# A streaming encoder layer with gathered experts: two passes over the token tiles become three

## The diff under test

The passes become three: the first prompt tile alone, the sample tile alone, the last three prompt tiles. The order of the experts follows (`ORDER`). All 64 groups of the first two expert tiles lie in the second and third pass: 30 groups in the second, the other 34 in the third. The attention of the first prompt tile takes four heads at a time, that of the sample tile a pair of heads and four streams at a time. The cached keys and values no longer lie in the rows' buffers, which the gathers fill during the sample pass: they lie in parts of other tiles that are free then, keys in three slots, values in eight pieces. The gathers are unrolled in Python before and after; their list follows the new order. A third pass reads the 11 weight blocks a third time.

```diff
-PASSES = [[0, 1], [2, 3, 4]]
+PASSES = [[1], [0], [2, 3, 4]]
+FIRST, SAMPLE, REST = 0, 1, 2
+ORDER = [u for tiles in PASSES for u in tiles]
+SAMPLE_COST = {"att": 14, "attsum": 8, "ln": 8, "query": 3.5}
+IN_SAMPLE_PASS = 30
 def att_units(p):
-    return HEADS // 2 if p == 0 else HEADS
+    return {FIRST: HEADS // 4, SAMPLE: HEADS, REST: HEADS}[p]
...
-    peers = [(t, g) for t in (0, 1) for g in range(NGRP)]
+    peers = [(e, g) for e in (0, 1) for g in range(NGRP)]
...
         for h in range(att_units(p)):
-            if p == 0:
-                body += [("kturn", h, b) for b in range(DEC_B)]
+            if p == SAMPLE:
+                c, half = divmod(h, 2)
+                body += [("kturn", c, b) for b in range(4 * half, 4 * half + 4)]
...
-    start = items.index(("pickstep", 0, 1, 0, 0))
-    costs = [COST.get(it[0], 0) for it in items[start:]]
-    out, done, spent = items[:start], 0, 0
-    for it, cost in zip(items[start:], costs):
-        out.append(it)
-        spent += cost
-        want = int(len(peers) * spent / sum(costs) + 1e-6)
+    out, done = items[:starts[SAMPLE]], 0
+    for a, b, upto in ((starts[SAMPLE], starts[REST], IN_SAMPLE_PASS), (starts[REST], starts[-1], len(peers))):
+        stretch, before, spent = items[a:b], done, 0
+        total = sum(cost(it) for it in stretch)
+        for it in stretch:
+            out.append(it)
+            spent += cost(it)
+            want = before + int((upto - before) * spent / total + 1e-6)
...
-        vc = vflat.rearrange("p (s b h r d) -> p s b h r d", s=2, b=DEC_B, h=2, r=KR)
-        kTc = uflat[:, 0:4096].rearrange("p (b r k) -> p b r k", b=DEC_B, r=KR)
-        kc = tok_rows[:, :, :].rearrange("p a d -> p (a d)").rearrange(
-            "p (b r h d) -> p b r h d", b=DEC_B, h=2, r=KR)
+        KC_SLOTS = 3
+        kc = [kT[:, :, (2 + s) * P:(3 + s) * P] for s in range(KC_SLOTS)]
+        kTc = [f[:, DC * P + 512 * s:DC * P + 512 * (s + 1)] for f in (hflat, mflat) for s in range(DEC_B // 2)]
+        vc = [t.rearrange("p (h r d) -> p h r d", h=2, r=KR) for t in (
+            v_sb[:, 2, :], v_sb[:, 3, :], v_sb[:, 4, :], q_or_top[:, 1024:1536],
+            work[:, 640:1152], work[:, 1792:2304], work[:, 2944:3456], work[:, 3456:3968])]
...
-            for e in range(NT):
-                pool.wait_ge(pick_done, nth(("pick", slot_in_pass[e][0], e)))
+            for e, u in enumerate(ORDER):
+                pool.wait_ge(pick_done, nth(("pick", slot_in_pass[u][0], u)))
                 for g in range(NGRP):
                     gathers(g % 2, NGRP * e + g)
```

More of the change, by code:

```diff
@@ L51, with cost @@
         "pickstep": 4.5, "pick": 4.5}
+SAMPLE_COST = {"att": 14, "attsum": 8, "ln": 8, "query": 3.5}
+IN_SAMPLE_PASS = 30
+def cost(it):
+    if it[0] in SAMPLE_COST and it[1] == SAMPLE:
+        return SAMPLE_COST[it[0]]
+    return COST.get(it[0], 0)
 def att_units(p):
-    return HEADS // 2 if p == 0 else HEADS
+    return {FIRST: HEADS // 4, SAMPLE: HEADS, REST: HEADS}[p]
 def plan():
     items = [("setup",)]
-    peers = [(t, g) for t in (0, 1) for g in range(NGRP)]
+    peers = [(e, g) for e in (0, 1) for g in range(NGRP)]
+    starts = []
     for p, tiles in enumerate(PASSES):
         n0 = p * WPP
+        starts.append(len(items))
         if p == 0:
@@ L96, in plan @@
         items += [("out", p, u) for u in tiles] + [("wload", n0 + 8), ("outend", p), ("fence", "out", p)]
-        early = [("pickstep", p, u, 0, k) for u in (tiles[:1] if p == 0 else tiles)
-                 for k in range(PICK_STEPS)]
+        early = [("pickstep", p, u, 0, k) for u in tiles for k in range(PICK_STEPS)]
         for m in range(UNITS):
@@ L114, in plan @@
         for u in tiles:
-            if p == 0 and u != tiles[0]:
-                items += [("pickstep", p, u, 0, k) for k in range(PICK_STEPS)]
             items += [("pickstep", p, u, 1, k) for k in range(PICK_STEPS - 1)]
             items.append(("pick", p, u))
-            if u <= 1:
-                items.append(("peerload", u))
+            if ORDER.index(u) <= 1:
+                items.append(("peerload", ORDER.index(u)))
         items.append(("fence", "pick", p))
-    start = items.index(("pickstep", 0, 1, 0, 0))
-    costs = [COST.get(it[0], 0) for it in items[start:]]
-    out, done, spent = items[:start], 0, 0
-    for it, cost in zip(items[start:], costs):
-        out.append(it)
-        spent += cost
-        want = int(len(peers) * spent / sum(costs) + 1e-6)
[L131 to L138, removed]
+    starts.append(len(items))
+    out, done = items[:starts[SAMPLE]], 0
[6 more added lines that the diff above has]
+            want = before + int((upto - before) * spent / total + 1e-6)
+            for n in range(done, want):
+                if n:
+                    t, g = peers[n - 1]
+                    if g == 0 and t:
+                        out.append(("ysum", t - 1))
+                    out.append(("add", t, g))
+                out.append(("dots",) + peers[n])
+            done = want
     assert done == len(peers)
@@ L344, in trunk @@
         q_pairs_clear = sem("q_pairs_clear")
-        kc_in = [sem(f"kc_in{b}") for b in range(DEC_B)]
+        kc_in = [sem(f"kc_in{s}") for s in range(KC_SLOTS)]
         vc_in = [sem("vc_in0"), sem("vc_in1")]
@@ L436, in fence @@
             if stage == "stored":
-                for n in (last("out", p) - 1, last("out", p)):
-                    wait_stored(eng, x1_out, n)
-                    wait_stored(eng, h2_out, n)
+                wait_pass_stored(eng, p)
             if stage == "query":
@@ L449, in wait_stored, with wait_pass_stored @@
             eng.wait_ge(sems[(n - 1) % 2], 16 * ((n + 1) // 2))
+        def wait_pass_stored(eng, p):
+            for n in range(max(1, last("out", p) - 1), last("out", p) + 1):
+                wait_stored(eng, x1_out, n)
+                wait_stored(eng, h2_out, n)
         def x_tile(it):
@@ L473, in z_banks, with z_view, att_view @@
         def z_banks(p, h):
-            return 3 * (h % 2)
+            return (2 if p == SAMPLE else 3) * (h % 2)
+        def z_view(p, h):
+            if p == REST:
+                return bank(z_banks(p, h), 3).rearrange("p (a t) -> p a t", a=3)[:, :, 0:TMAX]
+            return bank(z_banks(p, h), 2)[:, 0:Z_COLS[p]]
+        def att_view(buf, p):
+            if p == REST:
+                return buf.rearrange("p (a t) -> p a t", a=3)
+            return buf[:, 0:Z_COLS[p]]
+        Z_COLS = {FIRST: 4 * P, SAMPLE: 5 * P}
         block = ctx.enter_context(nc.Block())
@@ L567, in store_proj, with load_keys, load_values @@
                         sp.dma_start(conv_prompt[0, 0], src[P - HIST:P, :]).then_inc(turn_out[n % 2], 16)
[L569 to L583, removed]
+            def load_keys(n):
+                c, b = divmod(n, DEC_B)
+                if n >= KC_SLOTS:
+                    sp.wait_ge(kturn_mm, n - KC_SLOTS + 1)
+                for h in range(2):
+                    sp.dma_start(kc[n % KC_SLOTS][:, :, HD * h:HD * h + HD],
+                                 cache_k[0, b, 2 * c + h].rearrange("(p r) d -> p r d", r=KR)
+                                 ).then_inc(kc_in[n % KC_SLOTS], 16)
+            def load_values(c, half):
+                if c >= 1:
+                    sp.wait_ge(att_o, unit(SAMPLE, 2 * (c - 1) + half))
+                for b in range(4 * half, 4 * half + 4):
+                    sp.dma_start(vc[b].rearrange("p h r d -> p h (r d)"),
+                                 cache_v[0, b, 2 * c:2 * c + 2].rearrange("h (p r) d -> p h (r d)", r=KR)
+                                 ).then_inc(vc_in[half], 16)
             def store_out(it):
@@ L592, in load_peer_rows @@
             def load_peer_rows(t):
+                u = ORDER[t]
                 if t >= 2:
@@ L595, in load_peer_rows @@
                     wait_stored(sp, y_out, t - 1)
[L596 to L603, removed]
+                wait_pass_stored(sp, slot_in_pass[u][0])
+                sp.dma_start(tok_rows[:, t % 2, :], h2_dram[u]).then_inc(rows_in[t % 2], 16)
+                sp.dma_start(tok_rows[:, 2 + t % 2, :], x1_dram[u]).then_inc(rows_in[t % 2], 16)
             def store_y(t):
                 sp.wait_ge(y_read, t + 1)
-                sp.dma_start(tile_of(y_prompt, y_sample, t), tok_rows[:, 2 + t % 2, :]).then_inc(y_out[t % 2], 16)
+                sp.dma_start(tile_of(y_prompt, y_sample, ORDER[t]), tok_rows[:, 2 + t % 2, :]).then_inc(y_out[t % 2], 16)
             for i, it in enumerate(items):
@@ L623, in _ @@
                     store_proj(it)
-                elif kind == "projend" and it[1] == 0:
-                    load_cache(0, "v")
-                    load_cache(1, "v")
                 elif kind == "kturn":
[L628 to L633, removed]
+                    n = nth(it) - 1 + KC_SLOTS
+                    if n < DEC_B * (HEADS // 2):
+                        load_keys(n)
+                elif kind == "attsum" and it[1] == SAMPLE and it[2] // 2 + 1 < HEADS // 2:
```

(130 more changed lines are left out.)

114 lines of the change are left out of this document (50 added, 64 removed).

## The program it belongs to

```python
h = rmsnorm(x, norm1_g)
q, k, v, a, gate = split(h @ w_in)                  # 5 blocks of 512 columns
att = stick_breaking(q, k_all, v_all)               # 8 heads of 64; sample: cache first
c = silu(layernorm(dwconv31(a * sigmoid(gate))))
x = x + concat(att, c) @ w_out

def peer(tok):                                      # tok = rmsnorm(x, norm2_g)
    qh = (tok @ peer_wq).reshape(T, 8, 2, 128)
    sv, si = top_k(einsum('thcd,ckd->thck', qh, peer_keys), 16)
    ... 256 sums of pairs for each head, top_k again -> eidx, top_s
    g = softmax(top_s)
    act = gelu(einsum('thkd,td->thk', peer_u[eidx], tok))
    return einsum('thk,thkd->td', g * act, peer_v[eidx])
x = x + peer(tok)
```

## The kernel as it stood

| | before |
|---|---|
| time, median of 3 (lowest, highest) | 2564.56 us (2557.7, 2569.56) |
| profiled execution: its time, span | 2559.89 us, 2557.7 us |
| busy: TensorE, VectorE, GpSimd, ScalarE | 1810.9, 1474.9, 1540.8, 432.2 us |
| first projection matmul starts | 28.5 us |
| first and last gather issue start | 457.3 us, 2538.3 us |
| moved by DMA | 757.71 MB, of which 671.17 MB on the queue of the gathers |
| mean granted TensorE clock | 0.816 |

### Profiler output for the unedited kernel

One profiled execution on the slowest core, in us unless ns is written; L12 is line 12 of the kernel. 1 busy time (PEld: TensorE's weight loads), 2 busy tenths in 40 slices (PEclk: granted clock), 3 DMA queues, 4 the chain that ended last, 5 costly groups with the idle time before them and its releaser, 6 DMA issues.

```text
span 2557.7 us, 17278 instructions
## 1 busy us (share of the span) xinstructions
PE 1810.9 (71%) x4703; PEld 899.8 (35%) x4703; DVE 1474.9 (58%) x3224; ACT 432.2 (17%) x978; POOL 1540.8 (60%) x1298
## 2 busy tenths in 40 slices
PE   6979796379988877986756565666665665666655
PEld 3567555134444433543322222222222222222222
DVE  0542329864776745679998545545555455555454
ACT  1121210142244423111111100100101000101000
POOL 0000000666656656567777777777777877777775
PEclk9856798689988988988877778777777777777777
DMA  6623043789987869988988999999999999999997
GB/s 203 210 54 87 1 148 132 263 310 363 366 303 266 275 220 411 343 321 308 318 308 315 391 354 356 346 345 355 376 357 355 341 352 355 357 357 349 346 346 284
DMA packets 266640, 757.71 MB, mean 296 GB/s; under 512 B 66687, under 2 KB 75155, under 8 KB 266560
## 3 DMA queue, kind: packets, MB, share of 16 engines
q0 software_dynamic: 184320, 671.17, 72.0%
q1 hardware_dynamic: 82248, 85.71, 10.1%
HBM read 745.97 MB, written 11.04 MB: 296 GB/s over the span
## 4 chain that ended last, share of the span: by engine, by line
POOL 37%; issue 15%; DVE 8%; PE 5%; DMA 3%; ACT 1%; POOLq 0%; DVEq 0%; ACTq 0%
POOL u_rows L693 21%; POOL v_rows L693 16%; PE ps L972 3%; DVE u_rows L1546 3%; DMA u_rows<-in_peer_u_dram,idx 3%; PE ps L952 1%; DVE mixT L1401 1%; DVE work L1490 0%; DVE work L1486 0%; DVE q_or_top L1465 0%; ACT L1048 0%; DVE q_or_top L1472 0%; DVE mixT L1466 0%; ACT diag L1232 0%; DVE q_or_top L1469 0%
## 5 line engine op out<-in xcount | busy, mean ns | idle before, releaser
L972 PE MATMUL ps<-v_rows,diag 128*128 128x512 f32 x1920 | 1104.5, 737 | 609.8 <-ACT diag L1232 554.9
L693 POOL DMA_INDIRECT u_rows<-in_peer_u_dram,idx x640 | 865.9, 1353 | 646.1 <-DVE gates L1534 451.5
L1546 DVE CUSTOM_DVE_ANT_0 u_rows<-u_rows,tok_rows 128x1024 f32<-128x1024 f32 x640 | 746.8, 1222 | 572.5 <-DMA u_rows<-in_peer_u_dram,idx 572.5
L972 PEld LDWEIGHTS ps<-v_rows,diag 128*128 128x128 f32 x1920 | 444.7, 240 | 1245.1 <-issue 766.4
L693 POOL DMA_INDIRECT v_rows<-in_peer_v_dram,idx x640 | 671.0, 1048 | 350.4 <-issue 184.3
L1225 ACT ACTIVATE gelu<-dots 128x4 f32<-128x4 f32 x160 | 32.9, 205 | 1382.5 <-DVE dots L1546 1382.5
L1564 DVE SCALAR_TENSOR_TENSOR tok_rows<-v_rows,coef,tok_rows 128x1024 f32<-128x1024 f32 x160 | 205.6, 1285 | 62.5 <-DMA v_rows<-in_peer_v_dram,idx 58.8
L1232 ACT ACTIVATE diag<-ident,coef 128x128 f32<-128x128 f32 x480 | 157.6, 391 | 236.7 <-DVE coef L1554 236.4
L753 PE MATMUL ps<-wbuf,hT 128*128 128x512 f32 x400 | 176.4, 597 | 1.4 <-DVE hT L1337 1.4
L952 PE MATMUL ps<-hT,wbuf 128*128 128x256 f32 (+1 forms) x512 | 149.2, 447 | 2.3 <-ACT hT L1204 2.3
L952 PEld LDWEIGHTS ps<-hT,wbuf 128*128 128x128 f32 x512 | 99.8, 198 | 47.1 <-issue 8.4
(11 more groups left out here) (171 smaller groups left out, 1075.1 us busy)
## 6 DMA issues: line engine op xcount, KB each, us to landing
wbuf<-in_w_in_dram SPq DMA_DIRECT2D x10, 2048.0 KB, 9.7
wbuf<-in_peer_wq_dram SPq DMA_DIRECT2D x8, 2048.0 KB, 13.8
u_rows<-in_peer_u_dram,idx POOLq DMA_INDIRECT x640, 6.2
v_rows<-in_peer_v_dram,idx POOLq DMA_INDIRECT x640, 6.1
tok_rows<-in_cache_k_dram SPq DMA_DIRECT2D x64, 128.0 KB, 3.0
wbuf<-in_w_out_dram SPq DMA_DIRECT2D x4, 2048.0 KB, 10.1
v_rows<-in_cache_v_dram SPq DMA_DIRECT2D x32, 256.0 KB, 6.0
work<-in_x_prompt_dram SPq DMA_DIRECT2D x7, 512.0 KB, 9.5
```

The source lines that it names most:

```text
L693: nc.gpsimd.indirect_dma_start(rows[:, half, k, :], None, table[0], bass.IndirectOffsetOnAxis(ap=idx[:, n * GRP + k:n * GRP + k + 1], axis ...
L972: ins = pe.matmul(y_ps[:, 512 * j:512 * j + 512], diag[:, half, k, :], v_rows[:, half, k, 512 * j:512 * j + 512], start=(opens and k == 0) ...
L1546: ins = v.tensor_tensor_reduce(u_rows[:, half, k, :], u_rows[:, half, k, :], tok_rows[:, t % 2, :], 1.0, 0.0, ALU.mult, ALU.add, dots[:, h ...
```

## Forecast, written ahead of the run

Row gathering, once begun, was taken to end the kernel, with TensorE's ordered work setting the middle: gathers' start 220 + middle 1140 + last three expert tiles 1158 = 2518 us, rounded down to 2510, range 2430 to 2590.

## On the chip

Run time went up by 6.0%.

| | before | after |
|---|---|---|
| time, median (lowest, highest) | 2566.62 us (2557.7, 2569.56), 4 runs | 2713.23 us (2713.12, 2733.57), 4 runs |
| ratio, 95% interval | | 1.0597 [1.0541, 1.0653] |
| span of the profiled execution | 2557.7 us | 2711.0 us |
| first gather issue | 457.3 us | 209.4 us |
| last list of picks (index) made | 1396.4 us | 1557.0 us |

The kernel became 6 per cent slower. Its gathers do start 248 us earlier, and the three tiles of experts at the end take what they took. The stretch between lost it all and more: from the first gather to the last list of picks it took 939 us before and 1348 us after. The gathers' line of the kernel after, against the earlier trace rows: starts, and what GpSimd's idle time ended with.

The account below looks back on a forecast made before the run.

Parts of the forecast that it names:

- The gathers start near 220 us in place of 457: Start of the kernel: a first pass of the prompt tile alone hands over its gates earlier, so gathers start 237 us earlier.
- The last three expert tiles take what they took: End of the kernel: three tiles of experts run alone, left as it is by the change, 1158 us to the end.
- The sample pass adds 300 us of TensorE work to the stretch between and makes it 1035 us: Middle, gathers of two tiles beside the trunk: TensorE grows by about 300 us to 1035, VectorE by about 250 to 940.
- At 90 per cent busy the stretch takes 1140 us: Middle: TensorE's ordered work, not the gathers, sets it; at an estimated 90 per cent busy about 1140 us, 197 more.
- Eleven more weight loads fit in: Middle: eleven more weight loads of 2 MB, 65 us at 355 GB/s, fit into its 1140 us.
- TensorE's idle time while the second tile was picked is filled: Middle: this idle time is filled now, the reason given for rounding 2518 us down to 2510.
- The way to the other side: Sample pass attention: expert groups wait inside its ordered chain; TensorE at 80 per cent, middle 1294 us, kernel 2672; slower 0.15.

## Review

### Why the prediction was wrong

The forecast was 2510 us with a range of 2430 to 2590, faster with a chance of 0.75. The kernel took 2713.23 us in place of 2566.62, a ratio of 1.0597 [1.0541, 1.0653]. **The main cause is one key slot too few**: the new place of the cached keys holds three blocks, a unit of the sample tile's attention turns four, and the fourth is loaded only when the first is done. TensorE stood still for up to 18 us at a time. It waited 119 us in all for keys, of which 16 us stay with a fourth slot, and the other engines, which follow the same order, waited with it. With a fourth slot and nothing else changed the kernel took 2598.69 us, 114.5 us less. The second cause is that the third pass reads 23 MB of weights once more: with those loads cut to four columns on top of the fourth slot it took 2565.58 us, the time of the kernel before.

The forecast was a sum of three terms: the start of the gathers, the stretch from there to the end of the third pass, and the three expert tiles behind it. Point by point:

- *The gathers start near 220 us in place of 457.* Right: 209 us.
- *The last three expert tiles take what they took.* Right: 1154 us from the last list of picks to the end, against 1161.
- *The sample pass adds 300 us of TensorE work to the stretch between and makes it 1035 us.* About right: 991 us (428 in the sample pass, 563 in the last). VectorE was put too high, at 940 us; it was busy 784. What the forecast missed is that this is only moved work. Up to the last expert tiles TensorE does 1110 us of it after the change and 1094 before, so the earlier start of the gathers can only gain what TensorE's idle time shrinks.
- *At 90 per cent busy the stretch takes 1140 us.* **This is the step that failed.** It took about 1350 us, with TensorE 73 per cent busy, because the waits for keys were put at nothing and the share was too high even without them. The 90 per cent had no row behind it (and 1035 us at 90 per cent are 1150 us, not 1140). TensorE had been busy 78 per cent of the same stretch before, and with the fourth slot it was busy 975 of 1232 us, 79 per cent. At that share the 991 us of work take 1254 us and the sum is 209 + 1254 + 1154 = 2617 us: slower than before, without any stall. The kernel with the fourth slot took 2598.69 us.
- *Eleven more weight loads fit in.* Wrong by 33 us with the fourth slot and 37 us with three, which is what thin loads took off. TensorE waited 25.5 us for blocks of `w_in` in the sample pass, where the kernel before shows no wait for weights at all. With the fourth slot, thin loads cut these waits from 24.6 to 2.6 us; where the other 11 us went is not shown.
- *TensorE's idle time while the second tile was picked is filled, so the sum is rounded down by 8 us.* Half true and no gain. From 440 to 480 us the kernel before had TensorE idle throughout; in the kernel after, while the last picks of the sample tile were made, it was busy 35 of the 60 us from 780 to 840. But at the start of the sample pass it now waits 23.6 us for the tile of `x`, and its idle time up to the last expert tiles rose from 306 to 450 us, and is 349 us with the fourth slot.
- *The way to the other side: expert groups wait inside the sample tile's chain of attention steps, TensorE is 80 per cent busy, 2672 us.* It came nearest in time and place, but for another reason. If the groups within the chain were the harm, moving 28 of the 30 groups from the sample pass to the last one should help with the fourth slot in place; it made the kernel slower, 2641.56 against 2598.69 us. The chain waited for loads, and the diff showed it in one line: three slots, four blocks to a unit, eight slots before.

What the traffic of the gathers does to other loads was also left out of the forecast. A load of one head's keys landed in 3.0 us in the kernel before (medians), where no gather ran yet, in 10.3 us beside the gathers, and in 3.4 us when all but two expert groups were moved out of the sample pass; in that kernel, still with three slots, the waits for keys shrank from 119 to 43 us. The stall is the missing slot times this latency. The Trainium skill says in "DMA: Bandwidth & Descriptors", section "SWDGE vs HWDGE vs iDMA", that each DMA engine takes turns between its internal queues, and that DMAs issued from GpSimd and those issued from SyncE feed different ones. The trace agrees so far as the loads of SyncE slow down beside gathers of GpSimd, 10.3 against 3.4 us. No run here shows the turns themselves.

### What to carry to other kernels

When a buffer is moved to a smaller place, count its slots against the number of blocks that one unit of the in-order program takes in one go; here one slot short cost 14 to 18 us, a full load latency, in six of the eight units, and the latency to reckon with is the one under the new traffic. When work is moved and not removed, forecast the busy share from the rows of the same stretch (78 per cent here), and ask which idle time the move fills; an earlier start of the bottleneck's transfers is worth only the idle time that it fills on the engine whose order feeds them. Here it filled none, and the times before and after were equal once the stall and the extra reading of weights were gone.

### What was not expected of the hardware

- A key load of 128 KB in pieces of 256 bytes often took SyncE far longer to issue beside the gathers. The median issue was 0.70 us, 0.63 before, but 23 of the 64 took 2.3 to 5.7 us, and all 64 together 127 us. In the kernel before four took more than 2 us and all 64 together 56 us; with the expert groups moved out of the sample pass none did. SyncE is thus held up too, though it computes nothing.
- TensorE's busy time for the same 1816 matmuls of the sample pass fell from 428.2 to 411.5 us when the stalls were gone. The mean granted clock of that stretch, a mix of its two levels of 1.2 and 2.4 GHz, rose from 0.76 to 0.81. In the 9 us right after the stall shown above it was 0.50, the lower level, and the score matmuls, which follow each stall, took 56.0 us in all with three slots and 37.5 with four. What TensorE saved here came on top of the waits, which is part of why the fourth slot gave 114.5 us where the waits for keys fell by 103.
- Two query passes with 128 tokens each cost TensorE little more than one with 256: 69.8 us of matmuls against 61.6, though the trace has 512 of them in place of 256. Their weight loads, which overlap the matmuls, took 67.5 us against 50.3. In the whole stretch up to the last expert tiles TensorE's work was 1094.5 us with the fourth slot and 1093.6 before.
